# One block of engine programs for all stages up to the router, with waits for single producers between the stages

### What is the reference?

```python
for i in range(2):                                    # first block
    xn = rms_norm(h, norm_mix[i])
    h = h + (moba_attention(xn, ...) if i == 0 else rwkv7_time_mix(xn, ...))
    h = h + conv_ffn(rms_norm(h, norm_ffn[i]), ...)   # w_gate, w_up: 1024x2816, w_down: 2816x1024
x = rms_norm(h, norm_final)

for l in range(2):                                    # second block
    mod = silu(c) @ ada_w[l] + ada_b[l]
    sh1, sc1, g1, sh2, sc2, g2 = split(mod, 6)
    h = rmsnorm(x, ln1_g[l]) * (1 + sc1) + sh1
    xr, yr, q, k, v = split(h @ w_in[l], ...)
    x = x + g1 * (concat(rg_lru(causal_conv(xr)) * gelu(yr), diff_attention(q, k, v)) @ w_out[l])
    h = rmsnorm(x, ln2_g[l]) * (1 + sc2) + sh2
    x = x + g2 * (swiglu(h, ...) if l == 0 else moe(h, router, ...))   # 8 experts, top 2
out = rmsnorm(x, final_g)
```

### What was edited?

The stages from the first normalization to the second mixer of the second block share one block: each engine's programs of all these stages run one after the other, with no wait for all engines in between. The router and the experts keep blocks of their own. Where one stage uses what another makes, or writes over what another reads, a wait for that producer or reader is added. The two normalizations without `joined` get it, so that ScalarE starts on the first 128 tokens once their sum is done. Two semaphores of the router are merged into others.

```diff
+        joint = [None]
+
+        @contextmanager
+        def engine_programs():
+
+            if joint[0] is not None:
+                yield joint[0]
+            else:
+                with nc.Block() as block:
+                    yield block
+
+        def open_joint():
+            stack = ExitStack()
+            joint[0] = stack.enter_context(nc.Block())
+            return stack
+
+        def close_joint(stack):
+            stack.close()
+            joint[0] = None
...
-        def norm_rows(k, row):
+        def norm_rows(k, row, joined=False):
 
             with ExitStack() as stage:
                 gain = sb(f"gain{k}", [P, D], stage=stage)
-                with nc.Block() as block:
+                with engine_programs() as block:
                     @block.sync
                     def _(sp):
+                        if joined:
+                            sp.wait_ge(summed, sums[0])
                         sp.dma_start(gain[:], row.broadcast_to([P, D])).then_inc(gain_in, 16)
...
+                            if joined:
+                                act.wait_ge(summed, sums[0] - TT + t + 1)
                             nc.scalar.activation(xn[:, t, :], resid[:, t, :], ACT.Square,
...
                     if self.joined:
                         act.wait_ge(summed, self.sums + t + 1)
+                    elif self.k == 5:
+                        act.wait_ge(normed, TT * 4 + t + 1)
                     nc.scalar.activation(xn[:, t, :], resid[:, t, :], ACT.Square,
                                          accum_out=stat[:, t:t + 1]).then_inc(squares, 1)
...
-                    if self.parts:
-                        ins.then_inc(at_ready[b], 1)
+                    ins.then_inc(at_ready[b] if self.parts else columns, 1)
...
+        stages = open_joint()
...
+            begun = sums[0] - (TT if joined or norm is not None else 0)
...
                 zz = sb("zz", [P, 2, 512], stage=stage) if scale is not None else None
-                with nc.Block() as block:
+                with engine_programs() as block:
                     @block.sync
                     def _(sp):
+                        if begun:
+                            sp.wait_ge(summed, begun)
+                            sp.wait_ge(at_lo, 4 * no)
                         sp.dma_start(silu_c[:], a["c_2"].broadcast_to([P, D])).then_inc(c_in, 16)
...
-            with nc.Block() as block:
+            with engine_programs() as block:
                 @block.vector
                 def _(dve):
+                    dve.wait_ge(columns, 4)
                     dve_step.mark(nc.vector.tensor_tensor(xx[:, :, 1:T], AT[:, :, 0:T - 1], AT[:, :, 1:T], ALU.subtract))
...
                     for q in range(12):
+                        if q == 0:
+                            pe.wait_ge(lora_read, 12)
                         if q >= 4:
...
                     def interpolate(i):
+                        if i == 0:
+                            dve.wait_ge(lora_first, 3)
                         if i == 2:
                             dve.wait_ge(at_lo, 4 * numbers[1])
                         for k in range(KT):
...
                         dve.wait_ge(at_lo, 4 * numbers[1] + 4)
+                        dve.wait_ge(lora_read, 12)
...
                 @block.gpsimd
                 def _(pool):
+                    pool.wait_ge(bonus_done, 1)
+                    pool.wait_ge(rkv_read, 12)
                     pool.memset(Z.rearrange("p a b -> p (a b)"), 0.0).then_inc(inv_clear, 1)
...
+                    pe.wait_ge(beta_done, 2)
+                    pe.wait_ge(bonus_in, 2)
+                    pe.wait_ge(rkv_read, 12)
                     for m, (c, i) in enumerate(steps):
...
+                    for par in range(2):
+                        sp.wait_ge(o_done[par], 2)
+                    sp.dma_start(lw[:], a["rwkv_lnx_w"][0:1, :].broadcast_to([P, D])).then_inc(late_in, 16)
+                    sp.dma_start(lb[:], a["rwkv_lnx_b"][0:1, :].broadcast_to([P, D])).then_inc(late_in, 16)
                     feed(sp)
 
...
-        no = norm_turn(3, lambda f: v("norm_ffn", KT + f), then=ffn_plan[1]["gate", 0], look=2)
-        ffn(1, no, first["win0"], conv=1, finished=0)
-        norm_rows(4, a["norm_final"].rearrange("(a d) -> a d", a=1))
+        no = norm_turn(3, lambda f: v("norm_ffn", KT + f), then=ffn_plan[1]["gate", 0], look=2, joined=True)
+        sums[0] += TT
+        ffn(1, no, first["win0"], conv=1, finished=0, joined=True)
+        norm_rows(4, a["norm_final"].rearrange("(a d) -> a d", a=1), joined=True)
...
                         def score(h):
+                            if h == 0:
+                                pe.wait_ge(rotated2, 4 * l + 4)
+                                pe.wait_ge(win_read, 10 * l + 10)
                             if h >= 2:
                                 pe.wait_ge(d_masked, 8 * l + 2 * (h - 1))
...
+        close_joint(stages)
```

More of the change, by code:

```diff
@@ L1 @@
-from contextlib import ExitStack
+from contextlib import ExitStack, contextmanager
 import math
@@ L250, in build @@
         normed = sem("normed")
+        columns = sem("columns")
         turned = sem("turned")
@@ L1011, in load_lora, with ffn @@
             sp.dma_start(V[:, 1, :], a["rwkv_g2"][0]).then_inc(lora_in, 16)
-        def ffn(name, no, then, conv=None, scale=None, finished=None, norm=None):
+        def ffn(name, no, then, conv=None, scale=None, finished=None, norm=None, joined=False):
+            begun = sums[0] - (TT if joined or norm is not None else 0)
             at = ffn_plan[name]
@@ L1049, in _ @@
                     def _(pool):
+                        if begun:
+                            pool.wait_ge(summed, begun)
+                            pool.wait_ge(at_lo, 4 * no)
                         for n in range(ab, ab + len(places)):
@@ L1219, in _ @@
                                                                1.0, v(gname, finished * KT, KT), ALU.add, ALU.mult)
-                        add_projected(dve, last, scale, zz, joined=norm is not None)
+                        add_projected(dve, last, scale, zz, joined=joined or norm is not None)
                         if norm is not None:
@@ L1370, in _ @@
                     pool.wait_ge(exps, 4)
-                    pool.tensor_tensor(bet[:], bet[:], Ls, ALU.mult)
+                    pool.tensor_tensor(bet[:], bet[:], Ls, ALU.mult).then_inc(beta_done, 1)
                 @block.vector
@@ L1458, in _ @@
                     dve.wait_ge(bonus_done, 1)
-                    nc.vector.tensor_copy(bonus[:].rearrange("p t h -> p (t h)"), pb[4][:, 0:2 * HEADS])
+                    nc.vector.tensor_copy(bonus[:].rearrange("p t h -> p (t h)"), pb[4][:, 0:2 * HEADS]).then_inc(bonus_in, 1)
                 @block.scalar
@@ L1701, in _ @@
                     negate = lambda dst, src: nc.scalar.mul(dst, src, -1.0)
+                    act.wait_ge(taken, n0 + 3)
                     for m in range(8):
@@ L1790, in _ @@
                     outputs(dve, nc.vector.tensor_copy, 1, 1)
-        lnx_in = sem("lnx_in")
+        late_in = sem("late_in")
         y_sq = sem("y_sq")
@@ L1810, in build @@
             one = lambda z: z.rearrange("p (h a) -> p h a", a=1).broadcast_to([P, TT * HEADS, DH])
-            with nc.Block() as block:
+            with engine_programs() as block:
                 @block.sync
                 def _(sp):
-                    sp.dma_start(lw[:], a["rwkv_lnx_w"][0:1, :].broadcast_to([P, D])).then_inc(lnx_in, 16)
-                    sp.dma_start(lb[:], a["rwkv_lnx_b"][0:1, :].broadcast_to([P, D])).then_inc(lnx_in, 16)
+                    for par in range(2):
+                        sp.wait_ge(o_done[par], 2)
+                    sp.dma_start(lw[:], a["rwkv_lnx_w"][0:1, :].broadcast_to([P, D])).then_inc(late_in, 16)
+                    sp.dma_start(lb[:], a["rwkv_lnx_b"][0:1, :].broadcast_to([P, D])).then_inc(late_in, 16)
                     feed(sp)
@@ L1820, in _ @@
                     L = lambda ins: dve_step.link(dve, ins)
+                    for par in range(2):
+                        dve.wait_ge(o_read[par], 2)
                     L(nc.vector.reduce_sum(hs[:, 0, :], hv(Y[:]), AX))
@@ L1828, in _ @@
                     L(nc.vector.tensor_tensor(hv(Y[:]), hv(Y[:]), one(hs[:, 1, :]), ALU.mult))
-                    dve.wait_ge(lnx_in, 32)
+                    dve.wait_ge(late_in, 32)
                     rowb = lambda z: z.rearrange("p (a n) -> p a n", a=1).broadcast_to([P, TT, D])
@@ L1843, in _ @@
                     rest_to(dve, after + 2)
-                    add_projected(dve, n0 + 4)
+                    add_projected(dve, n0 + 4, joined=True)
                 @block.scalar
@@ L1858, in _ @@
                 def _(pe):
+                    for par in range(2):
+                        pe.wait_ge(o_read[par], 2)
                     pe.wait_ge(y_ready, 1)
@@ L1895, in mixer @@
             n0, n1 = first[f"win{l}"], first[f"wout{l}"]
```

(14 more changed lines are left out.)

### Where does the old version spend its time?

The page is one execution under the profiler, slowest core; times in us unless marked ns, Lnnn a source line. Parts: engine busy times, 40 slices in busy tenths (PEclk is TensorE's granted clock), DMA queues, the critical chain, the costliest instruction groups (busy, mean ns, idle before and its releaser), DMA issues. The chain is left out here.

```text
span 2362.9 us, 31451 instructions
## 1 busy us (share of the span) xinstructions
PE 2064.9 (87%) x12346; PEld 1808.7 (77%) x12347; DVE 1760.2 (74%) x1935; ACT 1244.5 (53%) x1215; POOL 62.4 (3%) x89
## 2 busy tenths in 40 slices
PE   6989987855689996769997956999999999999995
PEld 5879976845679896659996945888888888888884
DVE  5758774896358875757776654889888888989886
ACT  4644443611134444534333532777777777777773
POOL 0000000030000000000000000000000000000000
PEclk9999998976589998879998977999999999999998
DMA  6347760300237653218874311799898989899894
GB/s 226 126 170 266 300 219 36 124 1 2 89 132 258 245 216 117 107 61 298 309 299 155 125 68 72 299 342 367 327 375 336 375 333 373 326 349 358 344 363 151
DMA packets 78875, 533.92 MB, mean 226 GB/s; under 512 B 11600, under 2 KB 12880, under 8 KB 15024
## 3 DMA queue, kind: packets, MB, share of 16 engines
q1 hardware_dynamic: 71248, 480.91, 54.0%
q0 software_dynamic: 7376, 51.25, 5.9%
q10 hardware_dynamic: 144, 0.26, 0.0%
HBM read 531.34 MB, written 1.05 MB: 225 GB/s over the span
## 5 line engine op out<-in xcount | busy, mean ns | idle before, releaser
L2267 DVE TENSOR_TENSOR weights_lo<-ring,weights_hi 128x2048 fp32r<-128x2048 f32 x288 | 656.3, 2290 | 95.0 <-ACT weights_hi L2261 93.4
L2261 ACT CAST weights_hi<-ring 128x2048 fp32r<-128x2048 f32 x288 | 550.8, 1916 | 153.7 <-PE bank L2409 73.8
L338 DVE TENSOR_TENSOR weights_lo<-ring,weights_hi 128x2048 fp32r<-128x2048 f32 x162 | 375.0, 2317 | 211.5 <-ACT weights_hi L330 210.3
L523 PE MATMUL bank<-acts_hi,weights_hi 128*128 128x256 f32 x1600 | 462.3, 289 | 40.7 <-PEq L495 11.2
L523 PE MATMUL bank<-acts_lo,weights_hi 128*128 128x256 f32 x1600 | 456.9, 286 | 0.0
L523 PE MATMUL bank<-acts_hi,weights_lo 128*128 128x256 f32 x1600 | 456.8, 286 | 0.0
L330 ACT CAST weights_hi<-ring 128x2048 fp32r<-128x2048 f32 x162 | 309.0, 1909 | 273.0 <-PE bank L523 221.2
L523 PEld LDWEIGHTS bank<-acts_hi,weights_hi 128*128 128x128 f32 x1600 | 308.5, 193 | 46.5 <-issue 37.9
L2409 PE MATMUL bank<-weights_hi,xg_hi 128*128 128x512 f32 x768 | 307.7, 401 | 3.9 <-DVE xg_lo L2529 3.9
L523 PEld LDWEIGHTS bank<-acts_lo,weights_hi 128*128 128x128 f32 x1600 | 308.4, 193 | 2.9 <-issue 1.7
L523 PEld LDWEIGHTS bank<-acts_hi,weights_lo 128*128 128x128 f32 x1600 | 308.0, 192 | 0.0
(11 more groups left out here) (402 smaller groups left out, 2728.1 us busy)
## 6 DMA issues: line engine op xcount, KB each, us to landing
ring<-in_experts SPq DMA_DIRECT2D x288, 1024.0 KB, 5.1
ring<-in_dense SPq DMA_DIRECT2D x162, 1024.0 KB, 4.9
ada<-in_ada POOLq DMA_DIRECT2D x48, 1024.0 KB, 5.2
silu_c<-in_c SPq DMA_DIRECT2D x3, 512.0 KB, 4.5
resid<-in_x SPq DMA_DIRECT2D x1, 1024.0 KB, 6.5
out<-resid SPq DMA_DIRECT2D x1, 1024.0 KB, 4.0
cst<-in_consts SPq DMA_DIRECT2D x1, 649.5 KB, 8.7
kh<-in_rwkv_g SPq DMA_DIRECT2D x1, 512.0 KB, 9.1
```

The source lines that it names most:

```text
L338: nc.vector.tensor_tensor(split[1][:, n % SPLITS, :], ring[:, n % RING, :], split[0][:, n % SPLITS, :].bitcast(F32), ALU.subtract).then_in ...
L523: ins = nc.tensor.matmul(bank[:, f * T:(f + 1) * T], split[w][:, m % SPLITS, k * 256 + f * P:k * 256 + (f + 1) * P], acts[x][:, k, :], sta ...
L2261: nc.scalar.copy(split[0][:, (moe_first + j) % SPLITS, :], ring[:, slot, :]).then_inc(hi_ready, 1)
L2267: nc.vector.tensor_tensor(split[1][:, at, :], ring[:, (moe_first + j) % RING, :], split[0][:, at, :].bitcast(F32), ALU.subtract).then_inc( ...
```

### What were the times without the change?

| | |
|---|---|
| median of 3 runs | 2363.31 us |
| profiled execution | 2364.85 us |
| span of its trace | 2362.9 us |
| PE busy | 2064.9 us (87%) |
| DVE busy | 1760.2 us (74%) |
| ACT busy | 1244.5 us (53%) |
| POOL busy | 62.4 us (3%) |
| mean DMA rate | 226 GB/s |

### What was predicted before the run?

The prediction took short serial chains to bound the path between stages and TensorE inside projections. Its terms, 11.5 + 5.0 + 5.8 + 3.1 + 3.9 + 1, made 30 us less: 2333.5 us, range 2322 to 2346 us.

### Faster or slower?

The kernel now needs 1.3% less time.

The changed kernel takes 2334.04 us (median of 4 runs, 2328.74 to 2337.88) against 2364.05 us: a ratio of 0.9871, 95% interval 0.9851 to 0.9892, or 30.0 us less. The profiled execution is the shortest of the four, 2328.74 us with a span of 2326.9 us, so its trace shows more than the median gain.

What follows compares the result with a forecast made beforehand.

Steps and rivals of the forecast that it cites:

- the sixth start: Projection start where VectorE also does a weight block before the block ends: 5.0 us to be won.
- The projections' starts: At five projection starts TensorE needs only the first of four activation parts: 2.3 us each, 11.5 us.
- The mixers: In both mixers first scores are multiplied while VectorE finishes the first half; its 2.88 us wait goes twice: 5.8 us.
- The interpolation: In the RWKV mixer VectorE interpolates while ScalarE still reads, and ScalarE then rounds at once: 3.1 us.
- The normalizations: Two row normalizations gain a first half early: about 1.5 us at 681.45, 2.4 us around the first block's last normalization.
- gain vector's DMA: In the pair around the first block's last normalization, the gain vector was expected still to land late.
- time won ahead of it stays won: Inside a projection TensorE bounds, busy 192.90 of 199 us in a feed-forward stage, so time won before it is kept.
- The forecast's feared way: Shorter pauses lower TensorE's clock: two per cent of matmuls, 26 us, half the gain lost, 2374 us; slower had chance 0.02.
- The remaining ends: The block ends not covered by the other terms were to give about 1 us together.

Runs made afterwards that it cites:

- second comparison: The changed kernel, unedited, measured once more against the kernel before: 2335.42 us against 2364.65 us, ratio 0.9878.

### Why was the prediction right?

**The mechanism.** The prediction was that nothing is saved in work, and that a stage's first critical wait ends earlier because it is on one producer. It said 30 us less; 30.0 us were measured (2364.05 to 2334.04 us), and 29.2 us in a second comparison. The main cause is shown: in one block, with no end of a block put back, late starts at the six projections alone cost 13.8 us, late scores in two mixers with a late interpolation 8.7 us, and all of these with three late normalizations brought the kernel to 2363.72 us, 2.1 us under the kernel before beside it. Against the 29.2 us of the second comparison, the early starts carry 27 us by these medians; by the ratios (0.9878 for the changed kernel, 0.9982 with all the late starts) it is nearer 25 us. Three ends put back at places where the next stage had to wait anyway cost 0.33 and 0.39 us of idle on VectorE and 0.37 us on TensorE. The Trainium skill, "Trainium Architecture — The Big Picture", section "Inside one NeuronCore", says that the engines run in parallel and synchronize only through semaphores. These runs agree in so far as a single semaphore wait at the sixth start (5.17 us from VectorE's first part to TensorE) cost nearly what the block's end had (5.64 us): the price lies in what is waited for.

**The projections' starts.** The prediction took 2.3 us at each of five, 11.5 us in all, and 5.0 us at the sixth. The time from VectorE's first part to the first matmul fell from 2.96 to 0.82 us, five times 2.1 or 10.7 us, and from 5.64 to 0.83 us, 4.8 us, at the sixth. The term was 0.8 us too large because the first part was seen by TensorE 0.8 us after its start, where 0.6 us had been taken: a quarter of the 2.49 us that the four take together, while one part alone takes 0.68 us.

**The mixers.** 2.9 us each were forecast. VectorE's last weight block and its first masked score stand 2.21 us apart for 5.18 us: 3.0 us each. TensorE's first 16 score matmuls also took 2.00 us for 3.79 us before, at a granted clock of 1.00 for 0.50, as they come after 0.77 us of idle for 5.55 us. They now run beside the weight block, so their length no longer delays VectorE.

**The interpolation.** 3.1 us were forecast. From ScalarE's last read to the first matmul it was 4.96 us (389.65 to 394.61) and is 1.98 us (384.64 to 386.62), so 3.0 us. In the profiled execution 1.0 us of it is not seen at the next stage, as the low-rank stage ahead ran at a lower clock (0.82 for 0.89). That too is one trace: the second trace of the kernel before has 0.82 there, and against it 3.4 us are won over both stages (34.47 to 31.06 us).

**The normalizations.** 3.9 us were forecast. The one behind the RWKV mixer won 1.7 us (start of the sum to ScalarE's square, 2.98 to 1.31 us). The pair around the first block's last normalization won 0.8 and 1.7 us. Its gain vector's DMA was expected to land late, and it did: VectorE's wait there, on ScalarE before, is on that DMA after the change.

**What was kept.** The prediction had TensorE bound a projection, so that time won ahead of it stays won. That holds in the sum and not stage by stage. From the first matmul of the second feed-forward stage to the first sum behind it, with the same 1336 matmuls at a clock of 0.99 in all four traces, it was 195.43 and 195.83 us in the kernel before and 196.52 and 196.43 us in the changed one, so that 0.6 to 1.1 of the 2.1 us won at its start were lost again. In the first feed-forward stage it was 194.30 and 193.99 us before and 193.43 and 193.44 us after, so that 0.5 to 0.9 us came on top. The forecast's feared way, a clock granted lower for shorter pauses, did not show. It went the other way: the mean granted clock was 0.926 to 0.929 in five runs of the changed kernel and 0.919 to 0.923 in nine of the kernel before.

**What the sum doesn't hold.** The terms as measured are 10.7 + 4.8 + 5.9 + 3.0 + 4.1 us, 28.5 us. The remaining ends are three, for which 1 us was forecast; in the trace of before they took 0.30 and 0.32 us as VectorE's idle, and 0.20 us ahead of TensorE's first matmul of the chunk stage, 0.8 us together. The two profiled executions differ by 36.0 us in span, and most of the surplus is not the change's. 3.3 us stand in the RWKV mixer's chunk stage, where a second trace of the kernel before took 120.75 us for 124.04 us. 2.5 us stand behind the router, where no line was edited. That the terms add up to the measured 30.0 us so closely is in part luck: stages behind an early start came out 0.5 to 1.1 us longer or shorter, the third feed-forward stage took 219.22 us at a clock of 0.96 and 215.96 us at 0.98 in two traces of the changed kernel, and this was in no term. What could not be settled is why the kernel with three ends put back ran 4.9 us faster than the changed kernel beside it. Its trace shows a higher clock in one stretch (1.5 us) and a shorter expert part (3.7 us), but one trace doesn't say that this holds for the median.

### What carries over to other kernels?

Price the end of a block by the time between the moment when the next stage's first instruction on the critical engine has its inputs and the moment when the slowest engine is through: here that was 0.3 us at quiet ends, 2.1 us behind a split in four parts, 3.0 us ahead of the scores and 4.8 us where a weight block stood in between. These prices add up if the engine that starts earlier bounds the stage behind. To show which waits matter, keep the new structure and put single waits back; and compare two traces of the same kernel before anything is made of a few microseconds in a stage that nobody edited.

### What did the runs show of the hardware?

TensorE's granted clock differs between executions of the same code enough to move a stage by 3 us. The Trainium skill, "TensorE: Matmul & The Clock Gate", section "What's actually happening", says that the number of slow matmuls at a kernel's start varies from run to run of one kernel. These traces show such a variation in the middle of a kernel: the clock was 0.68 and 0.71 for the same 1008 matmuls of the chunk stage. It shows at the start of a stage as well. In the windows view of the first 134 matmuls of the first feed-forward stage, the kernel before (its first matmul 4.15 us after the last transpose) and then the changed kernel (2.02 us after it):

```profile
158.19:175.85 17.66, 17.66 (x134) 17.66 (x135) 9.20 (x9) 8.79 (x7) 1.06 (x2) 0.89 0.73 269
```

```profile
153.25:169.13 15.88, 15.88 (x134) 15.88 (x135) 10.90 (x15) 9.33 (x8) 0.00 (x0) 1.00 0.50 190
```

At 0.89 a part of the stretch ran at 1.2 GHz, at 1.00 all of it ran at 2.4 GHz, and that is 1.8 us. By the end of the stage 0.5 to 0.9 us of it are left. The eight traces show that the pause has a part in this and is not all of it. Each has five projection starts behind its first one. At the 20 starts behind 4.04 to 7.07 us of idle (the kernel before, and the kernels with late starts at the projections) TensorE's first matmul took 0.55 us every time. At the 20 starts behind 2.02 to 2.47 us of idle it took 0.35 or 0.36 us at 11 and 0.55 us at nine, as at 674.83 us in the changed kernel. What decides between the two there is open, and so is how much of the late starts' price is clock.

The part behind the router has no edited line that its loop runs, and still took 897.1 and 904.9 us in two traces of the changed kernel. The page's row of ScalarE's rounding of the experts' weights names what it waited for, in the first and then in the second of these traces:

```profile
L2316 ACT CAST weights_hi<-ring 128x2048 fp32r<-128x2048 f32 x288 | 550.8, 1916 | 153.4 <-PE bank L2465 69.0
```

```profile
L2316 ACT CAST weights_hi<-ring 128x2048 fp32r<-128x2048 f32 x288 | 550.6, 1915 | 166.6 <-DMA ring<-in_experts 75.5
```

The rounding waited most for TensorE in one and for the weights' DMA in the other, 13.2 us longer in all. The other six traces go the same way: from the router to the end 899.7 us with 153.7 us of such idle, 900.6 to 903.1 us with 158.9 to 161.2 us in four, and 906.0 us with 166.0 us, the largest part again on the DMA. The median time from issue to landing of an expert block was 5.1 and 5.4 us in the two shortest, 5.5 to 5.7 us in the middle four and 6.0 us in the two longest. That slower DMA makes the expert part longer fits this and was not tested.
